# Projection stage of a hybrid encoder block: more state buffers, weights split earlier, loads reordered, semaphores cleared elsewhere

## What was changed

In the projection stage the k tiles are kept in three rotary buffers that also serve as the read-back buffers, and there are four state buffers. The high parts of the next weights are made during the last tile of a part, block by block as TensorE signals that it is done with each; the low parts follow as before. The second tile is requested right behind the first weights. The block of SyncE that cleared the semaphores is gone: Pool clears a stage's semaphores in the next stage. In `retention_and_output`, ScalarE waits for the first tile's loads before it requests the output weights. A few semaphores of one-time setup are merged; that part of the diff is left out here.

```diff
-        rope, k_rot, k_tmp = ..., [mem.sb(f"p2_k_rot{b}", [P, HALF]) for b in range(2)], ...
-        kr, vb, state = ([mem.sb(f"p2_{x}{b}", [P, HALF]) for b in range(2)] for x in ("kr", "vb", "state"))
+        rope, k_rot, k_tmp = ..., [mem.sb(f"p2_k_rot{b}", [P, HALF]) for b in range(3)], ...
+        vb, state = [mem.sb(f"p2_vb{b}", [P, HALF]) for b in range(2)], [mem.sb(f"p2_state{b}", [P, HALF]) for b in range(4)]
...
+                def store_k(n):
+                    wait(sp, s["k3"], n + 1)
+                    sp.dma_start(dr["k"][tile(n)], k_rot[n % 3][:]).then_inc(k_st[n % 3], 16)
...
                 def load_k(n):
-                    wait(sp, k_st[b], 16 * (n // 2 + 1))
-                    wait(sp, s["bmm"], n - 1)
-                    sp.dma_start(kr[b][:], dr["k"][tile(n)]).then_inc(kr_ld[b], 16)
+                    b = n % 3
+                    if n < 3:
+                        for x in range(3):
+                            wait(sp, k_st[x], 16 * len(range(x, NT, 3)))
+                    wait(sp, s["bmm"], n - 2)
+                    sp.dma_start(k_rot[b][:], dr["k"][tile(n)]).then_inc(kr_ld[b], 16)
...
+                    if j == K_ and n >= 2:
+                        store_k(n - 2)
                     if j == V_:
+                        if n < 2:
+                            store_k(NT - 2 + n)
...
-                        load_k(n)
+                        if n:
+                            load_k(n - 1)
+                        if n == NT - 1:
+                            load_k(n)
...
                     sp.dma_start(raw[:, k, :], io["w_in"][...]).then_inc(w0_ld[k], 16)
+                load_t(1)
                 (small parameters)
...
                 load_channels(0)
-                for n in range(1, R):
-                    load_t(n)
+                load_t(2)
...
             def _(pool):
+                pool.wait_ge(s["par"], 16 * (CONV + 9))
+                for x in finished:
+                    pool.sem_clear(x)
...
                         last = three(pe, Z[b][:], t_hi[b][:, k, :], ...)
-                    last.then_inc(s["pmm"], 1)
+                        if n == NT - 1:
+                            last.then_inc(s["piece"] if k < KC - 1 else s["pmm"], 1)
+                    if n < NT - 1:
+                        last.then_inc(s["pmm"], 1)
...
             def slot(j, n, first, last):              # ScalarE
-                    if n == 0 and not first:
-                        wait(act, s["w_ld"], 16 * j)
-                        wait(act, s["pmm"], NT * j)
-                        for k in range(KC):
-                            act.copy(w_hi[:, k, :], raw[:, k, :]).then_inc(s["w_hi"], 1)
...
+                    if n == NT - 1 and not last:
+                        wait(act, s["w_ld"], 16 * (j + 1))
+                        for k in range(KC):
+                            if k < KC - 1:
+                                wait(act, s["piece"], (KC - 1) * j + k + 1)
+                            else:
+                                wait(act, s["pmm"], NT * (j + 1))
+                            act.copy(w_hi[:, k, :], raw[:, k, :]).then_inc(s["w_hi"], 1)
                     evict(j, n, first)
...
-                    wait(dve, b_st[1 - b], 16 * (n // 2 + b))
-                    dve.tensor_tensor(state[1 - b][:], faded[:], B[:], ALU.add).then_inc(s["up"], 1)
+                    wait(dve, b_st[(n + 1) % 4], 16 * ((n + 1) // 4))
+                    dve.tensor_tensor(state[(n + 1) % 4][:], faded[:], B[:], ALU.add).then_inc(s["up"], 1)
...
 def retention_and_output(...)
+                act.wait_ge(ld[0], 80)
                 for k in range(2):
                     act.dma_start(raw[:, 4 * k:4 * k + 4, :], io["w_out"][...]).then_inc(s[f"w_ld{k}"], 16)
...
                 steps(pool, step)
+                for x in finished:
+                    pool.sem_clear(x)
...
 def choose(...)                                       # first on Pool
+                for x in finished:
+                    pool.sem_clear(x)
...
-        with Semaphores(nc) as first:
-            project_first(nc, first.sem, io, dr, ident)
-            heads_and_recurrence(nc, first.sem, io, dr, rstd_lru, down)
-        retention_and_output(nc, sem, io, dr, ident, rstd_lru, down)
+        first, second, third = (Semaphores(nc) for _ in range(3))
+        project_first(nc, first.sem, io, dr, ident)
+        heads_and_recurrence(nc, second.sem, io, dr, rstd_lru, down, first.sems)
+        first.release()
+        retention_and_output(nc, third.sem, io, dr, ident, rstd_lru, down, second.sems)
+        second.release()
+        choose(nc, sem, io, dr, ident, pick, early, third.sems)
...
-    def __exit__(self, *error):
-        if not any(error):
-            with self.nc.Block() as block:
-                @block.sync
-                def _(sp):
-                    for s in self.sems:
-                        sp.sem_clear(s)
```

More of the change, by code:

```diff
@@ L366, in _, with heads_and_recurrence @@
                 slots(pe, slot)
-def heads_and_recurrence(nc, sem, io, dr, rstd_lru, down):
+def heads_and_recurrence(nc, sem, io, dr, rstd_lru, down, finished):
     W = [(0, P)] + [(P + i * 512, 512) for i in range(4)]
@@ L399, in heads_and_recurrence @@
         y = i_[1]
-        rope, k_rot, k_tmp = [mem.sb(f"p2_rope{b}", [P, 192]) for b in range(2)], [mem.sb(f"p2_k_rot{b}", [P, HALF]) for b in range(2)], mem.sb("p2_k_tmp", [P, HALF])
-        kr, vb, state = ([mem.sb(f"p2_{x}{b}", [P, HALF]) for b in range(2)] for x in ("kr", "vb", "state"))
+        rope, k_rot, k_tmp = [mem.sb(f"p2_rope{b}", [P, 192]) for b in range(2)], [mem.sb(f"p2_k_rot{b}", [P, HALF]) for b in range(3)], mem.sb("p2_k_tmp", [P, HALF])
+        vb, state = [mem.sb(f"p2_vb{b}", [P, HALF]) for b in range(2)], [mem.sb(f"p2_state{b}", [P, HALF]) for b in range(4)]
         faded = mem.sb("p2_faded", [P, HALF])
@@ L412, in heads_and_recurrence @@
         Z, G, S, B = ps[0:3], ps[3:6], ps[6], ps[7]
-        names = ("w_ld w_hi w_lo pmm ev cur par cst ab ex w1 ln eq num den rec l1p mx spt s4 ns4 hb x_ld g_ld u1 u2 u3 u4 gl y1 y2 "
-                 "ysq yhi ylo ssm st sinit sadd smean wld gmm th dn k1 k2 k3 vb fd bmm up").split()
+        names = ("w_ld w_hi w_lo pmm ev cur par cst ab ex w1 ln soft l1p mx spt s4 ns4 hb x_ld g_ld u1 u2 u3 u4 gl y1 y2 "
+                 "ysq yhi ylo ssm st sinit sadd smean wld gmm th k1 k2 k3 vb fd bmm up piece").split()
         s = {x: sem(f"p2_{x}") for x in names}
         t_ld, z_st = ([sem(f"p2_{x}{b}") for b in range(R)] for x in ("t_ld", "z_st"))
-        rope_ld, k_st, kr_ld, b_st = ([sem(f"p2_{x}{b}") for b in range(2)] for x in ("rope_ld", "k_st", "kr_ld", "b_st"))
+        rope_ld, b_st = [sem(f"p2_rope_ld{b}") for b in range(2)], [sem(f"p2_b_st{b}") for b in range(4)]
+        k_st, kr_ld = ([sem(f"p2_{x}{b}") for b in range(3)] for x in ("k_st", "kr_ld"))
         w0_ld = [sem(f"p2_w0_ld{k}") for k in range(KC)]
@@ L468, in store_z @@
                 def store_z(j, n):
[L470 to L474, removed]
+                    if j != K_:
                         sp.dma_start(dr["zq"][COLUMN[j], tile(n)], zs[n % R][:]).then_inc(z_st[n % R], 16)
+                def store_k(n):
+                    wait(sp, s["k3"], n + 1)
+                    sp.dma_start(dr["k"][tile(n)], k_rot[n % 3][:]).then_inc(k_st[n % 3], 16)
                 def load_rope(n):
@@ L481, in load_k @@
                 def load_k(n):
-                    b = n % 2
-                    wait(sp, k_st[b], 16 * (n // 2 + 1))
-                    wait(sp, s["bmm"], n - 1)
-                    sp.dma_start(kr[b][:], dr["k"][tile(n)]).then_inc(kr_ld[b], 16)
+                    b = n % 3
[4 more added lines that the diff above has]
+                    sp.dma_start(k_rot[b][:], dr["k"][tile(n)]).then_inc(kr_ld[b], 16)
                 def store_state(n):
                     wait(sp, s["up"], n + 1)
-                    sp.dma_start(dr["back"][tile(n)], state[(n + 1) % 2][:]).then_inc(b_st[(n + 1) % 2], 16)
+                    sp.dma_start(dr["back"][tile(n)], state[(n + 1) % 4][:]).then_inc(b_st[(n + 1) % 4], 16)
                 def slot(j, n, first, last):
@@ L546, in _ @@
                         sp.dma_start(dst, src.rearrange("(j p) -> p j", p=P)).then_inc(s["par"], 16)
-                sp.dma_start(down[:], io["c_down"]).then_inc(s["dn"], 16)
+                sp.dma_start(down[:], io["c_down"]).then_inc(s["par"], 16)
                 load_rope(0)
@@ L560, in _ @@
                     sp.wait_ge(z_st[b], 16 * users[b] * (LT - 1))
-                sp.wait_ge(b_st[0], 16 * (NT // 2 + 1))
-                sp.wait_ge(b_st[1], 16 * ((NT + 1) // 2))
+                for b in range(4):
+                    sp.wait_ge(b_st[b], 16 * len(range(b, NT + 1, 4)))
             @block.gpsimd
@@ L575, in _ @@
                 pool.memset(ss[:], 0.0).then_inc(s["sinit"], 1)
-                pool.wait_ge(s["dn"], 16)
+                pool.wait_ge(s["par"], 16 * (CONV + 9))
```

(49 more changed lines are left out.)

## What the kernel has to compute

```python
h = _rmsnorm(hs, norm1_g)
z = einsum('btd,dc->btc', h, w_in)            # 3072 columns: lru_x, lru_gate, q, k, v, g, 512 each
y_lru = _recurrent_group(lru_x, lru_gate, ...)  # conv, gates, forward and backward linear scan
y_ret = _retention_group(q, k, v, g, ...)       # rotary, chunks of 128, states forward and backward
hs = hs + einsum('btc,cd->btd', concat([y_lru, y_ret]), w_out)
hs = hs + _expert_choice_ffn(_rmsnorm(hs, norm2_g), ...)   # 16 experts, each takes 258 positions
return _rmsnorm(hs[:, 16:], final_g)
```

## The kernel as it stood

| what | value |
|---|---|
| median time of three runs | 2476.37 us |
| the profiled execution, its own time and its span | 2483.24 us, 2481.4 us |
| busy share TensorE, VectorE, ScalarE, Pool | 91%, 49%, 36%, 38% |
| mean granted TensorE clock | 0.946 |
| evictions of two neighbouring tiles in the last part, ScalarE, L696 | at 745.16 and 750.61 us |
| state stores (L489), median from issue to landing | 3.7 us |
| VectorE idle until a state store had landed, 13 times | 76.8 us |

### Its profile

One profiled execution on the slowest core, in us unless ns is written; L12 is line 12 of the kernel. 1 busy time (PEld: TensorE's weight loads), 2 busy tenths in 40 slices (PEclk: granted clock), 3 DMA queues, 4 the chain that ended last, 5 costly groups with the idle time before them and its releaser, 6 DMA issues.

```text
span 2481.4 us, 39501 instructions
## 1 busy us (share of the span) xinstructions
PE 2249.8 (91%) x15677; PEld 2080.3 (84%) x15677; DVE 1228.1 (49%) x1428; ACT 901.5 (36%) x1067; POOL 945.4 (38%) x952
## 2 busy tenths in 40 slices
PE   6997889999994899995199999999999999999994
PEld 5897677777773788884199999999999999999994
DVE  5321253544242665554645555555555555556564
ACT  4211423325351222222044444444444444445443
POOL 1000483530002776772444233443233443245343
PEclk9999898999996999997599999999999999999997
DMA  7733667786665455553246666777666777668893
GB/s 240 225 122 106 246 221 264 245 297 219 235 210 200 127 183 170 179 178 127 81 151 199 195 185 197 207 200 205 193 186 200 205 205 205 183 187 275 271 296 104
DMA packets 357667, 491.83 MB, mean 198 GB/s; under 512 B 25448, under 2 KB 282558, under 8 KB 355537
## 3 DMA queue, kind: packets, MB, share of 16 engines
q1 hardware_dynamic: 339488, 428.36, 53.4%
q0 software_dynamic: 14736, 49.81, 8.5%
q10 hardware_dynamic: 3360, 12.58, 1.3%
HBM read 388.52 MB, written 102.19 MB: 198 GB/s over the span
## 4 chain that ended last, share of the span: by engine, by line
PE 45%; DMA 2%; issue 1%; DVE 1%; POOL 1%; ACT 1%; ACTq 0%; DVEq 0%; POOLq 0%
PE p_U L72 7%; PE p_G L72 7%; PE p_U L73 7%; PE p_U L74 7%; PE p_G L74 7%; PE p_G L73 7%; PE p_Y L1964 2%; PE p_X L1954 1%; DMA p_raw<-in_w_down 1%; PE p_X L1940 1%; ACT p_w_hi L1702 0%; DMA p_xf<-s_acc 0%; DVE p_prow L1816 0%; POOL s_acc L2094 0%; DMA p_rows<-s_h,p_idx 0%
## 5 line engine op out<-in xcount | busy, mean ns | idle before, releaser
L1782 DVE TENSOR_TENSOR p_w_lo<-p_raw,p_w_hi 128x2048 fp32r<-128x2048 f32 x189 | 433.6, 2294 | 240.2 <-ACT p_w_hi L1702 240.2
L1702 ACT CAST p_w_hi<-p_raw 128x2048 fp32r<-128x2048 f32 x189 | 360.4, 1907 | 5.5 <-DMA p_raw<-in_w_down 5.5
L72 PE MATMUL p_G<-p_x_hi,p_w_hi 128*128 128x258 f32 x1024 | 292.7, 286 | 1.4 <-DVE p_x_lo L1786 1.4
L2024 POOL TENSOR_SCALAR p_hot<-lane,q_t 86x96 bf16<-86x96 f32 x366 | 292.8, 816 | 0.0
L72 PE MATMUL p_U<-p_x_hi,p_w_hi 128*128 128x258 f32 x1024 | 291.4, 285 | 0.0
L74 PE MATMUL p_G<-p_x_hi,p_w_lo 128*128 128x258 f32 x1024 | 290.3, 284 | 0.0
L73 PE MATMUL p_G<-p_x_lo,p_w_hi 128*128 128x258 f32 x1024 | 290.0, 283 | 0.0
L74 PE MATMUL p_U<-p_x_hi,p_w_lo 128*128 128x258 f32 x1024 | 288.8, 282 | 0.0
L73 PE MATMUL p_U<-p_x_lo,p_w_hi 128*128 128x258 f32 x1024 | 288.7, 282 | 0.0
L72 PE MATMUL p_ps<-p_w_hi,p_t_hi 128*128 128x512 f32 x544 | 231.2, 425 | 40.9 <-DVE p_w_lo L750 21.7
L2094 POOL DMA_INDIRECT s_acc<-p_ys,p_idx x45 | 76.1, 1690 | 472.1 <-DVE p_ys L1855 462.6
(11 more groups left out here) (308 smaller groups left out, 5198.8 us busy)
## 6 DMA issues: line engine op xcount, KB each, us to landing
p_raw<-in_w_gate SPq DMA_DIRECT2D x64, 1024.0 KB, 5.1
p_raw<-in_w_up SPq DMA_DIRECT2D x64, 1024.0 KB, 5.2
p_raw<-in_w_down SPq DMA_DIRECT2D x64, 1024.0 KB, 6.8
p_t_hi<-s_ht SPq DMA_DIRECT2D x68, 512.0 KB, 3.7
p_t_lo<-s_ht SPq DMA_DIRECT2D x68, 512.0 KB, 5.4
s_zq<-p_zs SPq DMA_DIRECT2D x51, 256.0 KB, 5.7
s_ht<-p_t_hi SPq DMA_DIRECT2D x17, 512.0 KB, 5.3
s_ht<-p_t_lo SPq DMA_DIRECT2D x17, 512.0 KB, 6.5
```

What stands on the lines that cost most here:

```text
L72: pe.matmul(out, a_hi, b_hi, start=start, stop=False)
L1702: act.copy(w_hi[i % 3][:], raw[:, i % 4]).then_inc(s["w_hi"], 1)
L1782: dve.tensor_tensor(w_lo[i % 3][:], raw[:, i % 4], f(w_hi[i % 3][:]), ALU.subtract).then_inc(s["w_lo"], 1)
L2024: pool.tensor_scalar(hot[:, m, :], lane[:, 0:SG], q_t[:, at_, m % 3:m % 3 + 1], None, ALU.is_equal).then_inc(s["hot"], 1)
```

## Timing with the edit

The edit saved 0.78% of the run time.

The changed kernel takes 2457.61 us, median of four runs (2457.07 to 2458.28), beside 2476.25 us for the kernel before (four runs, 2473.89 to 2481.38): 18.6 us less, a ratio of 0.9922 with a 95% interval of 0.9908 to 0.9937. The profiled executions differ by more, 2481.4 to 2455.7 us of span, because the one of before was a long one.

The account below looks back on a forecast made before the run. TensorE was taken to set the projection stage's pace, waiting mainly at its edges. Terms 6 + 8 + 3 + 5 + 3 = 25 us led from 2476.4 to about 2451 us, range 2439 to 2464.

Parts of the forecast that it names:

- Opening: Start of the projection stage: second tile requested right behind the weights, TensorE catches up about one tile, 5.45 us; estimate 6 us.
- Borders: Three borders between column parts: splitting weights behind the last tile's blocks hides nearly all of 10.6 us, 2 given back; 8 us.
- States: Projection stage's recurrence: four buffers take the store out of it; TensorE's own wait there is only 4.9 us, so 3 us.
- Clears: Between projection and next stage: Pool makes SyncE's clears while others work; the landing, about half the gap, stays; 5 us.
- The feared price of the clears on Pool: Next stage's end and start of the one behind: Pool's clears delay them; with held output weights, about 2484 us; slower 0.03.
- Held output weights: Next stage's start: ScalarE holds output weights until the first tile lands; of 32.4 us only 3 more counted.

Follow-up runs that it names:

- the second pair of traces: Kernel before and changed kernel, both unaltered, traced again on another occasion: spans 2478.1 and 2458.5 us, times 2479.22 and 2459.05 us.

## Afterwards

### Why the prediction was right in sum and wrong in its parts

The forecast was 25 us less, 2451 us, within 2439 to 2464; the kernel took 2457.61 us against 2476.25, and 2459.05 against 2479.22 when repeated. Direction and range held. Four of the five terms were mis-sized or laid on the wrong cause, and one large loss was not foreseen. That the sum fell inside the range is in part luck: by the second pair of traces all but the loss adds up to 32.2 us, and the loss is 12.7.

**The main cause.** The gain is three things of similar size less one loss. Taking the semaphore clears off the path between two stages: 7.4 us in the traces; with a SyncE block for them put back alone, 2468.40 us, 9.35 more than the changed kernel's 2459.05. Making the next weights' high parts behind the last tile: with that put back at the border alone, 2467.78 us, 8.7 more. SyncE's queue no longer held in part v ahead of the state stores: 7.8 us in the traces; with SyncE held again and two state buffers 6.24 us of it came back, and the kernel took 2465.38 us, 6.3 more, with ranges that overlap (2459.60 to 2472.22 against 2457.40 to 2463.39). The loss is 12.7 us at the fourth tile of part v, where TensorE waits for k to be read back.

**Opening, predicted 6 us.** The step was that TensorE catches up by one tile of 5.45 us because the second tile is requested earlier. It did go through that tile earlier, but the third tile's request moved from 253.60 us to 255.13, later than before: the parameter requests ahead of it took longer behind the inserted tile, 12.7 us instead of 11.0. At the third tile's eviction the changed kernel was 2.6 us ahead in one pair of traces of the two kernels and 4.4 in another; 2.4 and 2.6 were left at the end of part k. This is read from the traces; the opening was not changed back alone.

**Borders, predicted 8 us.** The step was that TensorE's 10.6 us of waiting for the low parts at the three borders would nearly vanish, less 2 us for the next tile's load. The size was right: 8.7 us more with the high parts made at the border again. But the border between parts v and q took almost no part: TensorE waited there 5.1 us before, 2.0 after, and 2.4 with the high parts made at the border again. VectorE makes the low parts behind its last state update, and before the change that one sat 7.9 us until a state store had landed; by the traces this piece belongs to the states. The borders in the two traces differ by 12.2 us, 3.5 more than 8.7; that piece is in it, and the granted clock, and they are not told apart further.

**States, predicted 3 us for four buffers.** The step was that four buffers take the store out of the recurrence, worth a little less than TensorE's own wait of 4.9 us. Wrong twice. The buffers are not the cause: with two of them and nothing else changed, part v kept its pace exactly (87.30 us for twelve tiles either way) and the kernel took 2462.27 us (2455.97 to 2463.24), a range that takes in the changed kernel's 2459.05. What counted is that SyncE's request for k, now with a third buffer and one tile later, no longer waits for a matmul just finished while everything else stands behind it. Which of the two, buffer or later request, frees it was not separated. In the one tile that stalls, the held queue brought SyncE late to nine loads for the next channels, and the state store that VectorE needed came behind these: 4.1 us after the matmuls whose result VectorE was to add, and with two buffers and nothing held 1.3 us ahead of them. It landed in some 6 us either way. Four buffers are a second cure for the same disease, worth 3.7 of 6.2 us where SyncE is held. And the price was low: it took the 4.9 us that TensorE waited, of which 4.3 stand in one wait, but that tile lasted 13.59 us instead of 6.35. The granted clock is most of the rest: it was 0.50 from 466.2 to 471.0 us, right behind the wait, with matmuls started 0.43 us apart instead of 0.23. The Trainium skill, "TensorE: Matmul & The Clock Gate", section "Wait — 56ns, not 53.3ns?", gives 426.7 ns from start to start for 512 columns at 1.2 GHz and 215.7 at 2.4; the 0.43 us agrees, and the 0.23 is a little more.

**Clears, predicted 5 us.** The step was that Pool makes them while others work. Right in mechanism, low in size: 7.4 us. The landing of the last store was taken as half of the 12.1 us between last store and next load; with the clears gone 4.75 us are left in all. The feared price of the clears on Pool did not show: the stage at whose end Pool makes them took 380.71 us with them and 380.60 without; and from the first load of `choose`, where Pool makes the rest, to the expert stage's first load it was 61.7 us before and after, in the second pair of traces.

**Held output weights, predicted 3 us.** The step was that ScalarE requests these weights only once the first tile has landed, so that the tile's work starts sooner. Nothing of it is seen at the first tile; over the whole stage the changed kernel gained 1.03 us more, from which cause was not settled. Pool's rotary work starts 7.4 us sooner behind the first load, but the copy of the first tile comes 21.85 us behind that load, before 21.19: ScalarE converts two blocks of these weights ahead of the copy, and could begin only 19.95 us behind the stage's first load, before 9.20. So TensorE's wait for the rotary work fell by 14.8 us, 7.4 of them the clears, and 8.0 came back as its wait for the copy. The prediction saw that order and still counted 3 us. The line alone was not taken out.

**Not foreseen: the read-back of k, -12.7 us.** The prediction let every us won at the borders reach the end. The k stores now run two tiles late, the first read-back waits until the last has landed, and that store is requested right behind the 2 MB of the next weights. TensorE waited 9.6 us, 10.2 when repeated, and its granted clock was 0.51 in the 5.1 us behind that wait (402.9 to 408.0 us of the repeated trace). With the weights requested at tile 5 of part v instead of tile 1, the wait was 3.7 us, the tile 7.1 us shorter and the kernel took 2454.03 us, 5.0 less. The Trainium skill, "DMA: Bandwidth & Descriptors", section "Two DMAs through the same engine are not ordered", says that within one queue of one DMA engine descriptors start in order, and that an author's ordering is the completion semaphore; the trace is in line with it: the store was requested 0.49 us behind the weights, and SyncE waited 15.0 us for its semaphore, 9.3 with the weights requested later.

### What to carry to other kernels

Read the queue of the engine that issues the DMAs as a program of its own: a request that waits holds everything behind it, and a small store requested behind a large load can land late. Here that order was worth 7.8 us one way and 5.0 the other, and the number of buffers nothing by itself. When a store lands late, look at what was requested ahead of it, and at what held that. Price a wait of TensorE with the slow matmuls that follow it, and before a border is closed check which engine's work comes last there.

### What the runs showed of the hardware

- 118 semaphore clears on SyncE with the block around them cost 7.46 us between two stages, 63 ns for each clear with its share of the block (7.46 / 118).
- After a wait of 4.56 us TensorE's granted clock was at the lower of its two levels, 1.2 GHz, from 466.2 to about 471 us, some 5 us; the tile was 7.2 us longer.
- The same kernel's border between parts k and v took 14.69 us in one trace and 16.34 in another (366.27 to 380.96, 365.87 to 382.21 us). TensorE was busy throughout both, with as many matmuls; the granted clock was 1.00 in one and 0.90 in the other. The border between v and q took 21.4 us at 0.92 and 24.0 at 0.79. So read a border's length from one trace only with its clock beside it.
